# First head's ranking moved ahead of the residual rows, V gathers brought closer over three heads, last tile finished in column chunks

### What is the reference?

```python
def peer_ffn(u, w_q, sub_keys, expert_u, expert_v):     # u: 256 tokens x 2048, float32
    q = (ut @ w_q).reshape(T, 8, 2, 128)
    s = jnp.einsum('thpd,pnd->thpn', q, sub_keys)
    top_s, top_i = lax.top_k(s, 16)                     # each half: 16 of 128
    ...                                                 # 16 x 16 sums, 16 best, softmax gates g
    idx = ...                                           # (T, 8 heads, 16) of 16384 experts
    def experts(args):                                  # chunks of 128 tokens
        act = jax.nn.gelu(jnp.einsum('cd,chkd->chk', xc, jnp.take(expert_u, ic, axis=0))) * gc
        return jnp.einsum('chk,chkd->cd', act, jnp.take(expert_v, ic, axis=0))

# reference(): a token mixer (RG-LRU and latent attention) first, then
x = layer_norm(DN_ALPHA * x + (1.0 + gt1) * mixed, ln1_g, ln1_b)
h = x * (1.0 + sc2) + sh2
y_ffn = peer_ffn(h, peer_wq, peer_keys, peer_u, peer_v)
x = layer_norm(DN_ALPHA * x + (1.0 + gt2) * y_ffn, ln2_g, ln2_b)
```

### What was edited?

VectorE computes h2 of both tiles, ranks head 0, and only then computes the residual rows (`x1`); the first gathers use the two buffers that h2 has released (slots 2 and 3), and head 1 is ranked after eight dot tiles and no longer after four. TensorE computes the first scores in the middle of a query unit. The last three head steps of tile 1 have their U and V groups in a new order. The last two experts are multiplied column chunk by column chunk, `finish(1)` starts on each chunk as it is done, and its norm is two fused VectorE operations a chunk, with ScalarE left only the square root.

```diff
         vslot = [at(R_G + 3 * D, D)] + ring + [pada[0], at(R_HT, D), at(R_HT + D, D)]
-        first_u = (0, 1, 2, 3, 4, 0, 1, 2, 5, 3, 6, 4, 7, 5, 6, 7)
+        first_u = (2, 3, 0, 1, 4, 2, 3, 5, 0, 1, 6, 4, 7, 5, 6, 7)
         diag = [at(W + 8192 + P * i, P) for i in range(8)]
...
                     pool.wait_ge(topk_ok, 1)
+                elif s == 0 and e < 4:
                     pool.wait_ge(dots_done, 2 * GROUP)
...
             last = NT * PH - 1
-            with pool.Fori(1, last - 1) as H:
+            with pool.Fori(1, last - 2) as H:
                 me.enter(H, 1, 2 * TOPK // GROUP)
...
                     v_group(H, q)
-            me.leave(last - 2)
+            me.leave(last - 3)
+            u_group(last - 1, 0, 0)
+            v_group(last - 2, 0)
+            v_group(last - 2, 1)
+            u_group(last - 1, 0, 1)
+            v_group(last - 2, 2)
+            u_group(last - 1, 0, 2)
+            v_group(last - 2, 3)
+            v_group(last - 1, 0)
+            u_group(last - 1, 0, 3)
+            v_group(last - 1, 1)
             u_group(last, 0, 0)
-            v_group(last - 1, 0)
-            v_group(last - 1, 1)
-            u_group(last, 0, 1)
             v_group(last - 1, 2)
             v_group(last - 1, 3)
+            u_group(last, 0, 1)
+            v_group(last, 0)
             u_group(last, 0, 2)
-            v_group(last, 0)
             v_group(last, 1)
...
-            def query_unit(u, half=(0, 1, 2, 3)):
+            def query_unit(u, half=(0, 1, 2, 3), depth=(0, 1, 2, 3)):
...
                     pe.wait_ge(in_ring[s], 16 * (B_WQ + SLOT_BASE + (1 if u >= 11 else 0)))
-                for k in range(4):
+                for k in depth:
                     kt = 4 * s + k
...
             last.then_inc(half_done, 1)
-            for s in range(RING):
+            query_unit(0, (2, 3), (0, 1))
+            pe.wait_ge(out_act, B_RNN + 1)
+            for q in range(2):
+                last = mm(ps[:, 4, q * P:(q + 1) * P], qT[0][:, q, 0:P], keysT[:, q, :], True, True)
+            last.then_inc(score0_done, 1)
+            query_unit(0, (2, 3), (2, 3)).then_inc(unit_used, 1)
+            for s in range(1, RING):
                 query_unit(s, (2, 3)).then_inc(unit_used, 1)
-                if s == 0:
-                    pe.wait_ge(out_act, B_RNN + 1)
-                    for q in range(2):
-                        last = mm(ps[:, 4, q * P:(q + 1) * P], qT[0][:, q, 0:P], keysT[:, q, :], True, True)
-                    last.then_inc(score0_done, 1)
             for b in range(1, 4):
...
-            def products(H, T, end=False):
-                for e in range(TOPK):
+            def products(H, T, count=TOPK, end=False):
+                for e in range(count):
                     q = e % (2 * GROUP)
...
                     last.then_inc(pv_done, 1)
+
+            def last_products(H, T, count):
+
+                pe.wait_ge(diag_ok, H * TOPK + TOPK)
+                for e in range(TOPK - count, TOPK):
+                    pe.wait_ge(in_v[e % 8], H * 32 + 32)
+                for j in range(4):
+                    for e in range(TOPK - count, TOPK):
+                        last = mm(ps[:, 4 * T + j, :], diag[e % 8], vslot[e % 8][:, j * 512:(j + 1) * 512], False, e == TOPK - 1)
+                    last.then_inc(y_done, 1)
...
                     products(H, T)
-                products((T + 1) * PH - 1, T, end=True)
-                pe.wait_ge(pv_done, 2 * GROUP + (T + 1) * EXPERTS)
-                pe.sem_inc(y_done, 1)
+                if T == 0:
+                    products(PH - 1, T, end=True)
+                    pe.wait_ge(pv_done, 2 * GROUP + EXPERTS)
+                    pe.sem_inc(y_done, 4)
+                else:
+                    products(NT * PH - 1, T, count=TOPK - 2)
+                    last_products(NT * PH - 1, T, 2)
...
             query(1)
+            weigh(0, 0, 1)
             gate_exp(0, 1)
             scores_out(1)
-            weigh(0, 0, 1)
             act.wait_ge(sc_out, 8)
...
                 A(rstd[T][:, 0:1], mv[T][:, 1:2], ACT.Sqrt, bias=eps_ln).then_inc(std1_ok, 1)
-                for c in range(4):
+                for c in range(4 if T == 0 else 0):
                     norm(T, c, T + 2)
...
             ln2_std(0)
-            loop(PH + 1, last - 1)
+            loop(PH + 1, last - 2)
+            act.wait_ge(topk_ok, last)
+            stage_scores(last, 0)
+            weigh(last - 1, 0, 0)
+            diagonals(last - 2, 0)
+            diagonals(last - 2, 1)
+            gate_exp(last, 0)
+            weigh(last - 1, 0, 1)
+            diagonals(last - 2, 2)
+            weigh(last - 1, 0, 2)
+            diagonals(last - 2, 3)
+            diagonals(last - 1, 0)
+            weigh(last - 1, 0, 3)
+            diagonals(last - 1, 1)
             weigh(last, 0, 0)
-            diagonals(last - 1, 0)
-            diagonals(last - 1, 1)
-            weigh(last, 0, 1)
             diagonals(last - 1, 2)
             diagonals(last - 1, 3)
+            weigh(last, 0, 1)
+            diagonals(last, 0)
             weigh(last, 0, 2)
-            diagonals(last, 0)
             diagonals(last, 1)
...
                 me.do(TT(h2[T], x1[T], mods[2], ALU.mult))
+            me.wait()
+            for T in range(NT):
+                me.do(TT(h2[T], h2[T], mods[1], ALU.add))
+            topk(0)
+            for T in range(NT):
                 me.do(TT(x1[T], x1[T], ln1[0], ALU.mult))
-                me.wait()
-                me.do(TT(h2[T], h2[T], mods[1], ALU.add))
+            me.wait()
+            for T in range(NT):
                 me.do(TT(x1[T], x1[T], ln1[1], ALU.add))
-            me.wait()
             dve.wait_ge(h2T_out, 4)
             V.memset(zeros, 0.0).then_inc(zero_ok, 1)
+            me.wait()
             dve.sem_inc(dots_done, 2 * GROUP)
-            topk(0)
...
                     gelu_of(0, q)
-                if e == GROUP - 1:
+                if e == 2 * GROUP - 1:
                     topk(1)
...
+            def normalized_last():
+
+                me.wait()
+                V.bn_aggr(mv[1], bn6[1][:, :, :]).then_inc(var_ok, 1)
+                dve.wait_ge(var_ok, 3)
+                for c in range(4):
+                    cs = slice(512 * c, 512 * (c + 1))
+                    me.do(STT(x1[1][:, cs], x1[1][:, cs], mv[1][:, 0:1], ln2[0][:, cs], ALU.subtract, ALU.mult))
+                    if c == 0:
+                        dve.wait_ge(std1_ok, 3)
+                        me.do(V.reciprocal(rstd[1][:, 1:2], rstd[1][:, 0:1]))
+                    me.wait()
+                    STT(x1[1][:, cs], x1[1][:, cs], rstd[1][:, 1:2], ln2[1][:, cs], ALU.mult, ALU.add).then_inc(ln2_ok, 1)
+
             def finish(T):
-                dve.wait_ge(y_done, T + 1)
                 for c in range(4):
+                    dve.wait_ge(y_done, 4 * T + c + 1)
                     cs = slice(512 * c, 512 * (c + 1))
...
                     me.do(V.bn_stats(bn6[T][:, c, :], x1[T][:, cs]))
+                if T:
+                    normalized_last()
+                    return
                 scale_of(T, T + 2)
```

### What did one profiled run look like?

One profiled execution on the slowest core, in us unless ns is written; L12 is line 12 of the kernel. 1 busy time (PEld: TensorE's weight loads), 2 busy tenths in 40 slices (PEclk: granted clock), 3 DMA queues, 4 the chain that ended last, 5 costly groups with the idle time before them and its releaser, 6 DMA issues.

```text
span 2427.4 us, 25183 instructions
## 1 busy us (share of the span) xinstructions
PE 2120.1 (87%) x8612; PEld 1434.8 (59%) x8612; DVE 1445.7 (60%) x2070; ACT 518.8 (21%) x1030; POOL 745.6 (31%) x766
## 2 busy tenths in 40 slices
PE   4899999999999899989978787877888777878796
PEld 3788888888999899878533333333333333333342
DVE  5734655547886646567665566646666666566433
ACT  1011331333333323322211111111111222112111
POOL 0000010110110000005666555554554555444441
PEclk7899999999999999999998988988898888888898
DMA  9975675754996646668999999999999999999995
GB/s 331 386 243 193 218 235 174 252 200 162 355 365 241 236 139 235 208 233 319 400 422 421 422 422 422 422 422 422 422 421 421 422 421 422 422 422 422 421 411 215
DMA packets 216148, 809.70 MB, mean 334 GB/s; under 512 B 24825, under 2 KB 45969, under 8 KB 149521
## 3 DMA queue, kind: packets, MB, share of 16 engines
q0 software_dynamic: 92160, 604.02, 61.1%
q1 hardware_dynamic: 123920, 204.77, 24.7%
HBM read 806.64 MB, written 2.10 MB: 333 GB/s over the span
## 4 chain that ended last, share of the span: by engine, by line
PE 49%; DMA 18%; DVE 17%; issue 9%; POOL 5%; ACT 1%; SPq 1%; DVEq 0%; POOLq 0%; ACTq 0%; PEldq 0%
PE ps L540 49%; DMA front<-in_peer_u,arena 14%; DVE front L1678 3%; DVE arena L1678 3%; DMA arena<-in_peer_u,arena 2%; POOL arena L491 1%; DMA front<-in_w_ada 1%; DVE arena L1237 1%; POOL arena L499 1%; POOL front L491 1%; SPq L336 1%; POOL front L499 1%; DVE arena L1586 1%; DVE arena L1589 1%; POOL arena L479 1%
## 5 line engine op out<-in xcount | busy, mean ns | idle before, releaser
L540 PE MATMUL ps<-arena 128*128 128x512 f32 (+4 forms) x2190 | 658.6, 455 | 135.5 <-ACT arena L1076 80.2
L540 PE MATMUL ps<-front,arena 128*128 128x512 f32 (+1 forms) x1344 | 633.9, 630 | 120.6 <-ACT arena L1076 113.8
L540 PEld LDWEIGHTS ps<-arena 128*128 128x128 f32 (+1 forms) x2190 | 389.3, 206 | 394.6 <-issue 267.0
L540 PEld LDWEIGHTS ps<-front,arena 128*128 128x128 f32 x1344 | 273.8, 206 | 474.8 <-issue 354.8
L1678 DVE CUSTOM_DVE_ANT_0 arena<-arena 128x2048 f32<-128x2048 f32 x120 | 274.0, 2292 | 281.3 <-DMA arena<-in_peer_u,arena 280.9
L540 PE MATMUL ps<-arena,front 128*128 128x256 f32 (+1 forms) x1888 | 424.4, 384 | 8.7 <-DVE front L1464 4.9
L540 PEld LDWEIGHTS ps<-arena,front 128*128 128x128 f32 x1888 | 362.0, 196 | 61.7 <-DVE front L1464 5.0
L1678 DVE CUSTOM_DVE_ANT_0 front<-front,arena 128x2048 f32<-128x2048 f32 x120 | 273.7, 2292 | 187.1 <-DMA front<-in_peer_u,arena 186.1
L1385 DVE TENSOR_TENSOR split_ring<-front,split_pada 128x2048 fp32r<-128x2048 f32 x72 | 165.0, 2292 | 127.7 <-ACT split_pada L984 127.3
L1064 ACT ACTIVATE arena<-arena 128x4 f32<-128x4 f32 x64 | 13.3, 207 | 972.9 <-DVE arena L1658 880.5
L479 POOL COPY arena<-arena 128x4 uint32 (+1 forms) x122 | 81.9, 671 | 374.0 <-PE ps L540 373.7
(11 more groups left out here) (235 smaller groups left out, 2227.7 us busy)
## 6 DMA issues: line engine op xcount, KB each, us to landing
front<-in_w_in SPq DMA_DIRECT2D x68, 1024.0 KB, 5.9
arena<-in_w_ada POOLq DMA_DIRECT2D x128, 512.0 KB, 5.9
front<-in_w_ada SPq DMA_DIRECT2D x64, 512.0 KB, 8.1
front<-in_w_rnn_out SPq DMA_DIRECT2D x16, 1024.0 KB, 5.6
front<-in_w_mla_out SPq DMA_DIRECT2D x16, 1024.0 KB, 5.1
front<-in_w_o SPq DMA_DIRECT2D x16, 1024.0 KB, 5.1
front<-in_peer_wq SPq DMA_DIRECT2D x13, 1024.0 KB, 5.5
arena<-in_w_ukv SPq DMA_DIRECT2D x16, 512.0 KB, 5.6
```

What stands on the lines that cost most here:

```text
L540: return pe.matmul(o, l, r, start=start, stop=stop, skip_group_check=True, **k)
```

### How fast was the old version?

| what | value |
|---|---|
| median of three runs | 2426.51 us |
| profiled execution: its time, its span | 2429.11 us, 2427.4 us |
| TensorE, VectorE, ScalarE, GpSimd busy | 87%, 60%, 21%, 31% |
| mean granted TensorE clock | 0.925 |
| DMA in a typical slice after 1214 us | 422 GB/s, over 90% busy |
| DMA rate in the two slices from 1092 and 1153 us | 319 and 400 GB/s |
| software DMA queue (all U and V gathers, and modulation weights) | 604.02 MB |

### What was predicted before the run?

From the join of queries and experts on, the gathers were taken as the bound (about 421 GB/s, 2.5 us a tile). Start, late gap and tail: 2426.5 - 4.5 - 1.0 - 6.4 = 2414.6 us, range 2409 to 2420 us.

### Faster or slower?

New time over old: 0.9985, so close to no change.

The kernel took 2423.01 us (median of 17 runs, 2420.65 to 2427.23) against 2426.21 us before on the same chip: a ratio of 0.9985, 95% interval 0.9979 to 0.9991. That is 3.2 us faster, where 2414.6 us (2409 to 2420) had been forecast. The profiled execution took 2423.27 us, its span is 2421.6 us.

What follows compares the result with a forecast made beforehand.

Steps and rivals of the forecast that it cites:

- The start, 4.5 us: Start of the gathers: earlier ranking shortens TensorE's 3.84 us idle, winning 2.4 us; GpSimd's copy and first issue about 2 us.
- Most of the start is lost at TensorE's gate: First gathers leave near 1085, not 1094 us; most gain lost as GpSimd waits 13.56 us for TensorE's products before 1198.
- The term for GpSimd's faster copy, about 2 us: At the start, GpSimd's copy (2.03 us) and first issue, slowed beside VectorE's dots, win about 2 us.
- The late gap, 1 us: In 2320 to 2340 us DMA at 389 GB/s loses about 1.5 us; spread V groups should recover 1 us.
- The last eight experts, unchanged at 27.72 us: After the last U group: 64 records still take 27.72 us, so catching up does not shorten that.
- The tail, 6.4 us: After the last gather: first column chunk ready 5.2 us before the end, norm saves about 1.2 us; together 6.4 us.
- The other side: In-order GpSimd: waiting V groups hold back U groups three or four times for 3 us; near 2430 us; slower 0.02.

### Why was the prediction wrong?

**The main cause.** The kernel won 3.2 us and not 11.9. Its tail was worth what was forecast, 6.4 us: with nothing but the tail, the kernel took 2420.71 us, 0.9971 of before, and the stretch from the start of the last U tile's dot product to the end fell from 50.7 to 44.3 us. The other two parts added nothing to that. The new order of the V gathers made TensorE idle 3.40 us ahead of the last eight experts (0.44 us before, 2.14 us with the old order and the new tail), and they ran the first of their records at half clock, which cost 2.8 us: with four products of zeros in that idle time, and nothing else changed, the stretch went from 47.1 to 44.3 us. And the new start, counted on for 4.5 us, won none that could be seen: head 1's ranking, put behind eight dot tiles, held GpSimd's next gather back for 14.7 us.

**The start, 4.5 us: the step that failed.** The prediction said that an earlier ranking of head 0 would lead to an earlier ranking of head 2, and so leave 1.4 of the 3.84 us that TensorE waits for ScalarE. The chain in between does not carry the lead. Head 1's first gathers left at 1148.97 us, against 1149.01 before. Counted from the first transposes of h2, where the token mixer's own scatter is behind, ScalarE read head 2's ranking after 123.9 to 125.6 us in four traces with the new start, and after 123.3 to 124.8 us in three with the old one. And TensorE still waited 3.01 to 4.71 us in those four, and 2.40 to 3.84 us in those three. Two things eat the 10.3 us by which the first gather is earlier. VectorE's residual rows now stand behind the ranking, and only two buffers are free until they are done, so the third gather leaves at 1096.07 us, after 9.99 us in which GpSimd issued nothing. Then VectorE ranks head 1 between the eighth and the ninth dot tile, while GpSimd, which issues in order, waits 14.68 us for a buffer, and the DMA moves 4 and 0 GB/s in the two stretches from 1132 us on. Counted as length less bytes over 421.7 GB/s, from the first transposes of h2 for 145 us, the DMA lost 36.5 us before and 36.8 us after: 2.5 us less in the first 85 of them, 2.8 us more in the 60 behind. With the ranking of head 1 back behind four tiles, and all else of the change kept, the kernel took 2420.77 us against 2423.72 us beside it. In that one comparison, this part of the start cost about what the rest of it could win.

**Most of the start is lost at TensorE's gate: half right.** The prediction said that an earlier gather would only wait longer for TensorE's first products with V tiles. GpSimd does wait there, 11.51 us in one trace of the whole change and 13.21 in the other, against 13.56 before. But with the last query copied out of PSUM ahead of head 2's exponential this wait ended 3.6 to 5.0 us earlier, and the time moved only from 2423.72 to 2422.3 us, within the scatter. The gathers are held by this wait and by the traffic lost before it together; moving one alone gives little. The term for GpSimd's faster copy, about 2 us, was not a gain to count on either: the copy took 0.19 us in one execution and 2.08 in another of the same kernel. In the second a dot product of VectorE was already running when the copy began, and the copy ended 0.05 us after it; in the first it began 0.04 us ahead of the dot product. The dot product reads two operands from SBUF, the U tile and h2. The Trainium skill ("SBUF — State Buffer", section "Who interferes with whom") says that a VectorE instruction with two SBUF inputs contends with a GpSimd instruction that reads SBUF; the trace agrees.

**The late gap, 1 us: closed, but no gain of time is shown.** The prediction counted on DMA traffic that is missing near 2330 us. In 2320 to 2340 us the DMA moved 389 GB/s before and 423 after, which is 1.6 us of traffic. But the last U tile is not seen to come earlier for it: with the old start and the new tail, its dot product began 1324.2 us after the first transposes of h2 with the old V order and 1324.8 us with the new one, which is within the scatter.

**The last eight experts, unchanged at 27.72 us: wrong, 30.5 us.** The prediction saw that they can't start before the last U tile, and took their duration from a trace in which TensorE came to them from continuous work, with 0.44 us of idle time. Catching up is just what takes that work away. The rows show it: clock 1.00 and 3.67 us for eight records after an idle time of 0.38 or 2.14 us, clock 0.50 and 6.46 us after 3.40 us, 5.37 us after 4.29. So the two levels, 1.2 and 2.4 GHz, made a difference of 1.7 and 2.8 us in the two traces of the whole change. The Trainium skill ("TensorE: Matmul & The Clock Gate", "Part 1: The HAM clock gate") says the same in general: the clock is gated to half when TensorE has been idle, and activity releases it.

**The tail, 6.4 us: right in both terms.** The prediction had VectorE start on the first column chunk 5.2 us before TensorE's last record ends, and 1.2 us less for the norm. The chunk starts 5.1 us ahead (2404.40 and 2409.51 us), and from the aggregation to the end it is 8.9 us instead of 10.0. The saving was there, counted from a TensorE end that came 2.8 us late.

**The other side.** The prediction's strongest rival was that GpSimd's order would hold back U groups in the new V sequence, at 3 us each. That did not happen: the DMA stayed at 421 to 424 GB/s from 2300 to 2379 us. The sum of the parts is 6.4 us for the tail, 0 for the start, less 1.7 to 2.8 us for the clock, which makes 3.6 to 4.7 us; the medians differ by 3.2. The two profiled executions differ by more, 5.8 us (of which 1.0 is the mixer's), and single executions of one kernel scatter: 1324.5 and 1326.5 us from the first transposes of h2 to the last U dot product in two executions of the whole change. Most of this scatter arises before the steady stretch. Counted as above but for 165 us, the DMA lost 36.8 and 39.3 us in these two, and 38.6 us before; in all nine traces the last U dot product began 1286.8 to 1288.1 us after the first transposes plus this loss. The three traces with the old start lost 36.1 to 38.6 us, and four with the new one 36.8 to 40.4 us, so the start shows no gain here either. With head 1's ranking back behind four tiles the loss was the least of all, 35.8 us.

### What carries over to other kernels?

When a change frees an engine earlier, follow the lead through every instruction that stands in order behind it, on the engine that issues the transfers as well: an earlier first gather won nothing here, where a long piece of work came to sit between the uses that free the next buffers. And when a reordering lets TensorE catch up with its backlog, price the work behind the new idle time at the lower clock, or fill that idle time; a short fill of zero products gave 2.8 us back here. No kernel with both repairs, the earlier ranking of head 1 and the fill, was run.

### What did the runs show of the hardware that was not expected?

- An idle time of 2.14 us ahead of the last eight experts left the granted clock at 1.00 in the two kernels with the new tail and the old V order (3.67 us for eight records); after 3.30 to 4.29 us the same eight took 5.37 to 6.58 us, in five traces, at a clock of 0.50 where the whole change began them. The longest of these idle times did not have the longest records behind it: 5.37 us after 4.29, 6.58 after 3.30.
- The same holds at the end of the queries, where TensorE waits for ScalarE's copy of the last query: behind a wait of 1.11, 2.13 or 2.40 us the 32 records took 8.93 or 8.94 us; behind 3.01 to 4.71 us they took 10.30 to 10.59 us, in six traces. The mean granted clock of the 30 us around them was 1.00 in the first three and 0.94 in the six. So the longer waits cost 1.4 to 1.7 us on top of their own length, and they did so in one execution and not in another of the same start: 3.84 us in the kernel before, 2.40 us in the one with the tail alone.
- GpSimd's copy of four indices takes 0.19 us alone. One that begins while a VectorE dot product runs ends 0.04 to 0.05 us after that dot product: all 52 such copies of the whole change's trace do, and they take 0.31 to 2.09 us. The issue of a gather takes 0.94 us alone and mostly 1.9 to 3.0 us when it begins beside a running dot product.
